# Gated linear attention: the next head's weight block is split in halves inside the steps, and the output is scaled on ScalarE

### Which function is being tuned?

```python
oc_f, s_f = gla_chunk_scan(qc, kc, vc, gcf, s0)
oc_b, s_b = gla_chunk_scan(flip(qc), flip(kc), flip(vc), flip(gcb), s0)
ol_f, _ = gla_chunk_scan(ql, kl, vl, glf, s_f)
ol_b, _ = gla_chunk_scan(flip(ql), flip(kl), flip(vl), flip(glb), s_b)

def finish(o, r, dtype):
    o = rms_norm(o, g_head)          # over the 256 channels of a head, times a weight per channel
    o = o.transpose(0, 2, 1, 3).reshape(o.shape[0], o.shape[2], GLA_VAL_DIM).astype(dtype)
    return (o * jax.nn.silu(r)) @ w_out
y_lat = finish(ol_f + flip(ol_b), rl, h_lat.dtype)
y_ctx = finish(oc_f + flip(oc_b), rc, h_ctx.dtype) if need_ctx else None
```

### What was edited?

The split of the block is taken out of the end of a head and put into its middle, as two halves on both engines: on ScalarE behind the decays of the next head's first direction, on VectorE in steps 3 and 4. The scaling of the output by its inverse norm goes from VectorE to ScalarE, as the last part of `output_norm`; the weight per channel, which stood along the columns there, is multiplied in by `gate_output` behind the turn, where a channel is a partition. The table of weights on the chip therefore holds 4 columns of `g_head` in place of 512.

```diff
@@ splits_and_functions, output_norm
             fn(b.small[:, 32 + at:34 + at], b.small[:, 16 + at:18 + at], ACT.Exp, scale=-0.5) \
-                .then_inc(*R.made("osq_ready"))
+                .then_inc(*R.made("act_step"))
+            act.wait_ge(*R.own("act_step"))
+            for tt in range(2):
+                last = fn(b.go[:, 2 * half + tt, :], bank[6 + half][:, tt * DV:(tt + 1) * DV], ACT.Identity,
+                          scale=b.small[:, 32 + at + tt:33 + at + tt])
+            last.then_inc(*R.made("o_taken"))
@@ splits_and_functions, gla, loop over heads
             if ahead:
                 log_gate(h + 1, 0)
                 decays(h + 1, 0)
+                split_half(0)
+                split_half(1)
                 turned(h + 1, 0)
             else:
-                split()
+                split_half(0)
+                split_half(1)
                 gated_parts(0, 4, 1)
...
                 turned(h + 1, 1)
                 output_gate(h + 1, 1)
-                split()
                 g["taken"] += 1
@@ vectors, gla
-        def scale_output(h, half):
-            dve.wait_ge(*R.next("osq_ready"))
-            for tt in (2 * half, 2 * half + 1):
-                col = 32 + 4 * h + tt
-                last = stt(b.go[:, tt, :], bank[6 + half][:, (tt % 2) * DV:(tt % 2 + 1) * DV],
-                           b.small[:, col:col + 1], b.vec[:, gh:gh + DV], ALU.mult, ALU.mult)
-            last.then_inc(*R.made("o_taken"))
-
         def gate_output(h, c, o, n, turn_bank):
...
-            ttn(r, turn_bank[:, o:o + n], r, ALU.mult).then_inc(*R.made("ot_taken"))
+            stt(r, turn_bank[:, o:o + n], vec("g_head", gi * DV // P + c), r, ALU.mult, ALU.mult) \
+                .then_inc(*R.made("ot_taken"))
...
                 if s == 0:
                     if ahead:
                         log_gate(h + 1, 0)
-                    if h:
-                        scale_output(h - 1, 0)
...
                     take_gate(h, 1)
+                    split_half(0)
                 elif s == 4:
                     if ahead:
                         log_gate(h + 1, 1)
-                    if not last_layer:
-                        scale_output(h, 1)
+                    split_half(1)
...
                 elif ahead:
                     take_gate(h + 1, 0)
                     take_weights(h + 1, 1)
-                    split()
                     g["taken"] += 1
-                else:
-                    split()
-        scale_output(GH - 1, 0)
@@ layout and lay_out
-    ("g_head", 2 * DV)])
+    ("g_head", 2 * DV // P)])
-        ... "g_head": rows(a["gla_g_head_2"]),
+        ... "g_head": feat(a["gla_g_head_2"]),
```

More of the change, by code:

```diff
@@ L185 @@
     "zg_ready", "z_ready", "zlog_ready", "cum_ready", "expb_ready", "gaps_ready", "kd_exp", "kd_ready",
-    "kdt_ready", "kdt_taken", "att_ready", "att_taken", "s_ready", "s_taken", "o_ready", "o_taken", "osq_ready",
+    "kdt_ready", "kdt_taken", "att_ready", "att_taken", "s_ready", "s_taken", "o_ready", "o_taken",
     "ot_ready", "ot_taken", "tapw_ready", "strips_ready", "strips_taken", "strips_joined",
@@ L2528, in update @@
                     .then_inc(*R.made("s_taken"))
-        gh = VEC["g_head"][0] + gi * DV
-        def scale_output(h, half):
-            dve.wait_ge(*R.next("osq_ready"))
-            for tt in (2 * half, 2 * half + 1):
-                col = 32 + 4 * h + tt
-                last = stt(b.go[:, tt, :], bank[6 + half][:, (tt % 2) * DV:(tt % 2 + 1) * DV],
-                           b.small[:, col:col + 1], b.vec[:, gh:gh + DV], ALU.mult, ALU.mult)
-            last.then_inc(*R.made("o_taken"))
         def gate_output(h, c, o, n, turn_bank):
@@ L2869, in lay_out @@
         "c": np.stack([feat(a["c_2"]), feat(a["c_ctx_2"])], axis=2).reshape(P, -1),
-        "dt_b": rows(a["dt_bias"]), "a_log": rows(a["a_log"]), "g_head": rows(a["gla_g_head_2"]),
+        "dt_b": rows(a["dt_bias"]), "a_log": rows(a["a_log"]), "g_head": feat(a["gla_g_head_2"]),
     }
```

### Where does the old version spend its time?

One profiled execution on the slowest core, in us unless ns is written; L12 is line 12 of the kernel. 1 busy time (PEld: TensorE's weight loads), 2 busy tenths in 40 slices (PEclk: granted clock), 3 DMA queues, 4 the chain that ended last, 5 costly groups with the idle time before them and its releaser, 6 DMA issues.

```text
span 2992.7 us, 43416 instructions
## 1 busy us (share of the span) xinstructions
PE 2876.4 (96%) x18438; PEld 2344.0 (78%) x18438; DVE 1849.1 (62%) x2665; ACT 1143.1 (38%) x1608; POOL 310.7 (10%) x284
## 2 busy tenths in 40 slices
PE   8998999998999999999999999999999999998999
PEld 7888888997864787887657888777778887784899
DVE  4477776555456466764875777647656775546554
ACT  3245565444234322223344222234432223425443
POOL 1000003001000111112002011100111011000110
PEclk9999999999999999999999999999999999998999
DMA  8836324554211254432103344321034443221353
GB/s 291 329 133 254 127 90 164 183 185 155 99 43 38 89 197 155 175 141 107 65 36 137 145 184 173 135 103 50 29 130 166 176 176 113 100 71 43 141 183 127
DMA packets 59618, 407.02 MB, mean 136 GB/s; under 512 B 6520, under 2 KB 9848, under 8 KB 11168
## 3 DMA queue, kind: packets, MB, share of 16 engines
q1 hardware_dynamic: 58224, 400.00, 36.6%
q0 software_dynamic: 1200, 4.23, 0.5%
HBM read 402.60 MB, written 1.09 MB: 135 GB/s over the span
## 4 chain that ended last, share of the span: by engine, by line
PE 86%; DVE 8%; ACT 4%; issue 2%; POOL 0%; DMA 0%; DVEq 0%; ACTq 0%
PE bank L606 25%; PE bank L608 24%; PE bank L607 24%; DVE wlo L2003 2%; ACT whi L1351 2%; PE bank L1095 1%; DVE part L2445 1%; PE bank L1145 1%; PE bank L1257 1%; PE bank L1239 1%; PE bank L1223 1%; PE bank L1089 1%; PE bank L706 1%; PE bank L1099 1%; DVE xnlo L2437 1%
## 5 line engine op out<-in xcount | busy, mean ns | idle before, releaser
L2003 DVE TENSOR_TENSOR wlo<-raw,whi 128x2048 fp32r<-128x2048 f32 x276 | 635.9, 2304 | 437.5 <-ACT whi L1351 437.4
L1351 ACT CAST whi<-raw 128x2048 fp32r<-128x2048 f32 x276 | 525.9, 1906 | 637.5 <-PE bank L608 632.1
L606 PE MATMUL bank<-xnhi,whi 128*128 128x512 f32 (+1 forms) x1760 | 662.8, 377 | 39.4 <-DVE xnlo L2437 18.9
L608 PE MATMUL bank<-xnhi,wlo 128*128 128x512 f32 (+1 forms) x1760 | 649.5, 369 | 0.0
L607 PE MATMUL bank<-xnlo,whi 128*128 128x512 f32 (+1 forms) x1760 | 648.5, 368 | 0.0
L606 PEld LDWEIGHTS bank<-xnhi,whi 128*128 128x128 f32 x1760 | 335.4, 191 | 139.5 <-issue 59.6
L608 PEld LDWEIGHTS bank<-xnhi,wlo 128*128 128x128 f32 x1760 | 335.3, 191 | 56.0
L607 PEld LDWEIGHTS bank<-xnlo,whi 128*128 128x128 f32 x1760 | 336.0, 191 | 54.0 <-issue 0.2
L606 PE MATMUL bank<-hidhi,whi 128*128 128x512 f32 (+1 forms) x1024 | 373.5, 365 | 0.0
L608 PE MATMUL bank<-hidhi,wlo 128*128 128x512 f32 (+1 forms) x1024 | 372.1, 363 | 0.0
L607 PE MATMUL bank<-hidlo,whi 128*128 128x512 f32 (+1 forms) x1024 | 371.6, 363 | 0.0
(11 more groups left out here) (329 smaller groups left out, 4050.8 us busy)
## 6 DMA issues: line engine op xcount, KB each, us to landing
raw<-in_wall SPq DMA_DIRECT2D x317, 1024.0 KB, 4.8
vraw<-in_wall SPq DMA_DIRECT2D x60, 1024.0 KB, 4.8
x<-in_x SPq DMA_DIRECT2D x2, 1024.0 KB, 6.6
bias<-relative_offsets POOLq DMA_DIRECT2D x2, 768.0 KB, 6.9
x<-relative_offsets POOLq DMA_DIRECT2D x2, 768.0 KB, 9.4
out<-x SPq DMA_DIRECT2D x1, 1024.0 KB, 4.8
vec<-in_vec SPq DMA_DIRECT2D x1, 665.0 KB, 10.0
aqk<-aqk POOLq DMA_DIRECT2D x2, 256.0 KB, 3.3
```

The source lines that it names most:

```text
L606: mm(out, wh, xh, start=first, stop=False)
L608: return mm(out, wl, xh, start=False, stop=last)
L1351: nc.scalar.copy(b.whi[u % SPL][:], b.raw[pos % RAW][:]).then_inc(*R.made("hi_ready"))
L2003: ttn(b.wlo[u % SPL][:], b.raw[blocks[u] % RAW][:], b.whi[u % SPL][:], ALU.subtract).then_inc(*R.made("lo_ready"))
```

### How long did it take before?

| what | us |
|---|---|
| median of 3 runs | 2991.84 |
| the profiled execution, its own time | 2994.49 |
| its span | 2992.7 |
| TensorE matmul busy | 2876.4 (96%) |
| VectorE busy | 1849.1 (62%) |
| ScalarE busy | 1143.1 (38%) |
| TensorE busy in 860 to 880 (first GLA layer) | 17.62 of 20 |
| TensorE busy in 2750 to 2760 (last GLA layer) | 6.24 of 10 |

### Faster or slower?

The kernel now needs 0.52% less time.

The changed kernel took 2981.78 us (median of 6 runs, 2977.9 to 2983.97) against 2995.76 us for the kernel before in the same comparison: a ratio of 0.9948, 95% interval 0.9936 to 0.9959. That is 14 us less where 35 us were forecast; the time lies above the stated range. The profiled execution took 2983.80 us, its span is 2982.0 us against 2992.7 us.

What follows compares the result with a forecast made beforehand. TensorE was taken to set the pace inside a head and to stop at each turn between heads; 21 us in the first layer plus 14 us in the last made 35 us off 2991.84, giving 2957 us, range 2943 to 2973 us.

Steps and rivals of the forecast that it cites:

- a stop of 4.7 us per turn, 21 us in the first layer with the clock: First GLA layer, three turns between heads: TensorE stops while ScalarE and VectorE split a block; about 4.7 + 2.5 us each regained.
- 2.5 us of clock: First GLA layer: the first matmuls behind each stop run at a fallen clock; another 2.5 us per turn regained.
- 14 us in the last layer: Last GLA layer: gain from removing the same stop at three turns, the split ending the last head, and clock; 14 us.
- gains of 3.5, 2.5 and 4.5 us on its three turns: Last GLA layer: gains at the turns, limited behind the second and third by gates waiting for ScalarE; 3.5, 2.5, 4.5 us.
- about 2 us on the split at the end of the last head: Last GLA layer, end of the last head: gain for the split there, about 2 us.
- 1 to 2 us on the clock: Last GLA layer: clock gain of 1 to 2 us, counted in its 14 us.
- the halves of the split fit into the steps: Middle of a head: both engines have idle time for the split's two halves, 1.15 us each on VectorE.
- the 0.384 of a square: Output scaling in both GLA layers: ScalarE's cost per piece, taken from a square of that size, 0.384 us.
- the scaling is nearly without effect on the time: Both GLA layers: scaling moves 24 x 0.474 us off VectorE onto ScalarE; in most steps neither is on the chain.
- The rival: Eight heads: halves delay state updates, scaling lengthens norm to turn; 2 us lost each, no turn gain, 3008 us; slower: 0.03.

### Why was the prediction wrong?

**The main cause of the measured 14 us.** TensorE no longer stops at the end of a head in the first GLA layer. Its four heads took 122.9 us before and 110.2 us after. With the split alone moved the kernel took 2982.4 us (ratio 0.9952), with the scaling alone moved 2997.6 us (1.0005): the split is the gain, and the scaling on its own gives nothing. By the profiles, the last GLA layer gave none of the 14 us that were forecast for it (101.8 and 104.9 us in two profiles before, 105.2 after).

**The step that was mis-sized: a stop of 4.7 us per turn, 21 us in the first layer with the clock.** The forecast took TensorE to stand still for 4.7 us at each of three turns from one head to the next, and added 2.5 us of clock to each; the layer gave 12.7 us. The 4.7 us were the length of a stretch of the chain of waits that runs over ScalarE (1.90 us) and VectorE (2.31 us). TensorE was not idle all that time: beside it ran the next head's gates and the first updates of the state. Its own waits are 2.5, 2.5 and 3.7 us, 8.8 us in three turns where the forecast took 14. They went away; 2.3 us of new waits came up in the last head, which prepares no next head. That leaves 6.2 us of the 12.7 for the clock and all else, about 2 us per turn where 2.5 were forecast: TensorE's busy time fell from 114.1 to 108.0 us with as many matmuls, and the granted clock of the layer went from 0.93 to 1.00.

**The step that failed: 14 us in the last layer.** The forecast put gains of 3.5, 2.5 and 4.5 us on its three turns, about 2 us on the split at the end of the last head and 1 to 2 us on the clock. Head 3, the last, which holds the third turn and that end, gained 4.4 us (19.6 to 15.2) where the forecast comes to 6.5. Heads 1 and 2, behind the other two turns, became longer: 28.3 and 27.7 us before, 30.7 and 30.7 after. Three things were missed. First, the stop had hidden work: filler matmuls of 1.72 us, whose result nobody reads, and 1.05 us of the next head's gates stood under it, and now stand in the chain. From the end of one head to the transposing of the next head's keys it is 12.2 us where it was 13.7 and 13.1, so 1.6 and 0.9 us less and not 3.5 and 2.5. Second, TensorE meets the chain of VectorE and ScalarE, which prepares the next head, sooner and waits there instead: 10.3 us in all for the state updates against 4.0. Third, and this is the largest term, the clock was forecast as a gain and came as a loss: behind that wait the same 48 matmuls, from that transposing to the next wait for VectorE, took 11.0 us at a granted clock of 0.59 in each of heads 1 and 2, where they had taken 6.9 us at 1.00. These 4 us per head are more than the turns gave back.

That the clock sets the time there is shown by filling that wait: with four filler matmuls (3.43 us) behind step 1 of a head, where the wait falls, and none at its start, the 48 matmuls took 6.9 us again, the last layer 94.7 us at a granted clock of 0.96, against 105.2 us at 0.85, and the kernel 2973.2 us. With the fillers left out altogether the clock fell to 0.81 and the layer took 106.4 us. The Trainium skill ("TensorE: Matmul & The Clock Gate", Part 1: The HAM clock gate) states that the default is the throttled clock and "activity releases the throttle"; the pair of 0.96 and 0.81 with and without matmuls in the wait agrees.

**What the change is worth in the last layer is settled only roughly.** With the split put back in that layer alone, and the rest of the change kept, the kernel took 2987.0 us (ratio 0.9971 against 0.9948 for the whole change), so with the scaling on ScalarE the moved split helps there too, by some 5 us; the profiles give 3.2 us (108.4 and 105.2). But that layer's length varies by the execution: the unchanged kernel took 101.8 and 104.9 us in two profiles. In heads 1 and 2 the 48 matmuls tell the cases apart. With the split moved and the wait not filled they took 11.0 to 11.9 us in all six stretches of three kernels (the changed one, the one with the split alone, the one without fillers), wherever the scaling stood. With the split at the end of a head they took 6.9 us in all four of the unchanged kernel (two executions), and once 6.9 and once 10.0 or 11.5 us in each of the two kernels with the scaling on ScalarE. Whether the scaling makes the long stretches more frequent there (107.7 and 108.4 us with it) is open; one profile of each is too few.

**The other terms.** That the halves of the split fit into the steps was right for heads 0 to 2: no wait of TensorE for a split is left in either layer. In head 3 of the last layer they stand in the chain before state updates, with 0.49 and 0.90 us, and in head 3 of the first layer with 0.36 us. A half takes 1.217 us on VectorE where 1.15 were reckoned. The scaling takes ScalarE 0.472 us apiece, as much as it took VectorE (0.474), not the 0.384 of a square. That the scaling is nearly without effect on the time was right; it is worth 1.6 us in the first layer (111.8 us with it left on VectorE, 110.2 on ScalarE). The rival, halves of the split that push the state updates back in every head, came only in those pieces of head 3; of the scaling that lengthens the way from norm to turn, the first layer shows one wait of 1.1 us.

### What carries over to other kernels?

A piece in the chain of waits that runs over other engines is not the idle time of the engine one wants to keep busy: take that from the engine's own waits, and ask what work ran under the stop, since it comes back into the chain when the stop goes (here 4.7 us of chain were 2.5 to 3.7 us of waits). Where the next limit is a dependency chain over other engines, removing a stop moves the wait, and the clock's fall with it; look for what will stand behind the new wait (here 48 matmuls, 11.0 us in place of 6.9). Filler matmuls belong into the wait that is there now, so they have to move when a stop is moved (here 105.2 us became 94.7).

### What did the runs show of the hardware?

The same wait with the same instructions was followed by different stretches at half clock in two executions of one program, the kernel before: head 0 of the last layer had a granted clock of 0.93 once and 0.82 the other time, and took 26.1 and 29.1 us. The Trainium skill ("TensorE: Matmul & The Clock Gate", Part 1: The HAM clock gate) says of the matmuls that run cold at the start of a kernel that their number is "run-variable", 6, 11 or 14 in its case; the two profiles here show the like in the middle of a kernel. A single pair of profiles is then not enough to judge a stretch of this kind to within 3 us.
